# Memory key blocks first: a new order in the opening of an eight-core decoder step

## The chip, the cores and the metric

The kernel runs on the 8 NeuronCores of one Trainium2 chip. Each core owns 128 of the 1,024 prompt positions (with two positions of lead and a halo of 128 positions before them) and one of the eight samples of four positions. The cores run the same program and exchange nothing. The metric is device microseconds of the slowest core, median of the runs.

## The reference, cut to what matters

One inference step of a hybrid decoder with two layers, in float32. Each layer projects the normalised input, mixes tokens (sliding-window attention in layer 0, spatial gating in layer 1), attends into 256 memory tokens, adds the output projection, and then runs a feed-forward part with a causal convolution. What the change touches is the memory's keys and values of a layer and the first projections of layer 0:

```python
def memory_kv(mem, g, w, kg):
    kv = rms_norm(mem, g) @ w                       # (256, 1024) @ (1024, 512)
    mk, mv = jnp.split(kv, 2, axis=-1)
    mk = rms_norm(mk.reshape(n, m, X_HEADS, HEAD_DIM), kg)
    return mk, mv.reshape(n, m, X_HEADS, HEAD_DIM)
...
h = rms_norm(x, p['norm1_g'][i])
z = h @ p['w_in_a'][a]
q, k, v, xq = jnp.split(z, [A_Q, A_Q + A_KV, A_Q + 2 * A_KV], axis=-1)
```

Every core computes the memory's keys and values of both layers for itself.

## The kernel before, in words

All weights come as a stream of units of 128 x 1,024 float32 (512 KB). One unit is one block: eight matmuls, one for each 128 features, that add up in a PSUM bank 128 output features by the columns at hand. Blocks of layer 0 have 136 columns (own positions and sample) for `xq` (two blocks of memory queries) and `q` (six), 264 columns (halo in front) for `k` and `v` (two each), and 256 for the memory's `mk` and `mv` (two each and layer). A float32 matmul shows as two records in the trace. The units land in a ring of 15 places (`RING`); SyncE issues them in the order of `blocks_of_step`, with the other inputs in between (L570 to L592), and from the sixteenth on waits for the unit whose place it takes. Three PSUM banks serve the blocks in turn (`UNIT_BANKS = 3`): block number i uses bank i % 3, and TensorE waits until VectorE has evicted the block three before.

A written-out list of steps, `schedule()`, gives the order of work; each engine walks it and does its own part of each step, in order:

- `project(b)` is a block on TensorE (L721), in two halves `unit` and `rest`; `halves(b, between=...)` puts other steps between the halves; `evict` is VectorE's (`evict`, L1127 for q and xq, L1132 for k and v, L1135 for the memory), which multiplies by the tokens' 1/rms on the way.
- An RMS norm is done around the matmuls: the operand is scaled by its gain alone (`scale` on VectorE, L1248, for x; on GpSimd, L612 for the halo and L616 for the memory tokens), ScalarE squares it (`square`, `square_half`), VectorE adds the eight feature tiles (`x_tree`, L1169 to L1172, or `reduce`, L1186 to L1188), TensorE sums over the partitions (`sum`, L748 to L755), ScalarE takes the root (L994), VectorE the reciprocal (`mul`, L1207 or L1218). `total` is sum, root and mul of one of them. Of q, k, xq and mk the evicted block itself is squared and then multiplied by its own 1/rms (`STT`, L1237).
- Before anything else TensorE does 22 matmuls on a tile of ones (L676).

In the order before, x comes in two halves, then xq 0 and 1, six q, two k, v 0, mk 0 and 1, v 1. The memory tokens come as one transfer (L580) after unit 9. After that, window and memory attention go on in pairs of items (`pair`), each with a block of `mv` or of layer 1's `mk` behind it, the first window scores being L800. The rest is two feed-forward parts and layer 1.

Of the kernel before, what the change touches and what calls it, by code (L numbers as in the profile page):

```python
# [22 lines left out]
ALU = mybir.AluOpType  # L23
# [65 lines left out]
def blocks_of_step():  # L89

    whole = [(0, KD)]
    thirds = [(0, 8), (8, 8), (16, 6)]

    def tiles(kind, l, ts):
        return [(kind, l, t, whole) for t in ts]

    out = tiles("xq", 0, range(2)) + tiles("q", 0, range(NQ)) + tiles("k", 0, range(2))
    out += tiles("v", 0, [0]) + tiles("mk", 0, range(2)) + tiles("v", 0, [1]) + tiles("mv", 0, range(2))
    out += tiles("mk", 1, range(2)) + tiles("mv", 1, range(2))
    for l in range(2):  # L100
# [39 lines left out]
def schedule():  # L140
# [109 lines left out]


    for half in range(2):
        s.append(("square_half", half))
        for k in range(4 * half, 4 * half + 4):
            s.append(("scale", 0, k))
        s.append(("x_tree", half))
    project("xq", 0, 0)
    halves("xq", 0, 1, between=lambda: total("norm", 0))
# [5 lines left out]
    s.append(("ext_fill", "mem", 0))  # L264
    block("q", 0, 1)
    block("q", 0, 2)
    square("q", 0)
    block("q", 0, 3)
    total("q", 0)
    block("q", 0, 4)  # L270
    block("q", 0, 5)
    square("halo")
    reduce("halo")
    square("q", 1)
    project("k", 0, 0)
    total("halo")
    evict("k", 0, 0)
    halves("k", 0, 1, between=lambda: (total("q", 1), square("k", 0)))
    s.append(("ext_fill", "win", 0))
    s.append(("sum", ("k", 0)))  # L280
    s.append(("root", ("k", 0)))
    square("mem")
    evict("k", 0, 1)
    use("k", 0)
    square("k", 1)
    project("v", 0, 0)
    reduce("mem")
    halves("mk", 0, 0, between=lambda: total("k", 1))
    evict("v", 0, 0)
    halves("mk", 0, 1, between=lambda: total("mem"))  # L290
    evict("mk", 0, 0)
    evict("mk", 0, 1)
    square("mk", 0)
    block("v", 0, 1)

# [124 lines left out]
def hybrid_step(nc, d, o, slopes):  # L420
    ctx = ExitStack()
    with ctx:
# [90 lines left out]
        x_landed = [sem(f"x_half{i}_landed") for i in range(2)]  # L513
        halo_landed, mem_landed = [sem(f"halo_half{i}_landed") for i in range(2)], sem("memory_landed")
        first_half_landed = sem("first_half_unit_landed")
# [5 lines left out]
        summed, rooted, normed = sem("sums_of_squares"), sem("roots"), sem("normalised")  # L521
        scaled, halo_scaled, mem_scaled = sem("operand_scaled"), sem("halo_scaled"), sem("memory_scaled")
        v_turned, v_took = sem("v_turned"), sem("v_turned_taken")
# [34 lines left out]
        def _(sp):  # L558
# [9 lines left out]

            half = UNIT // 2
            sp.dma_start(x[:, 0:4], d["x_t"][:, 0:4]).then_inc(x_landed[0], 16)  # L570
            sp.dma_start(w[:, 0, 0:half], d["w"][0][:, 0:half]).then_inc(first_half_landed, 16)
            sp.dma_start(x[:, 4:8], d["x_t"][:, 4:8]).then_inc(x_landed[1], 16)
            sp.dma_start(w[:, 0, half:UNIT], d["w"][0][:, half:UNIT]).then_inc(landed[0], 16)
            for n in range(1, 8):
                load(n)
            load_halo(0)
            load(8)
            load_halo(1)
            load(9)
            sp.dma_start(mem_x[:, :, :], d["mem_t"]).then_inc(mem_landed, 16)  # L580
            load(10)
            sp.dma_start(tables[:, :], d["tables"]).then_inc(tables_landed, 16)
# [15 lines left out]
        def _(pool):  # L598
# [14 lines left out]

            def scale_mem(l):
                for k in range(KD):
                    pool.tensor_scalar(hm[:, l, k, :], mem_x[:, k, :], c(C_GAIN + KD * (4 + l) + k), None, ALU.mult) \  # L616
                        .then_inc(mem_scaled, 1)

            pool.wait_ge(mem_landed, 16)
            scale_mem(0)  # L620
# [3 lines left out]
            scale_mem(1)  # L624

# [46 lines left out]
        def _(pe):  # L672
# [5 lines left out]
            def unit(n, rest=False):  # L678
# [12 lines left out]
                for i, k in enumerate(OUT_ORDER[l] if kind == "out" else range(k0, k0 + kt)):  # L691
# [3 lines left out]
                    if kind in ("mk", "mv"):  # L695
                        if t == 0 and kind == "mk":
                            pe.wait_ge(mem_scaled, KD * l + k + 1)
                        operand = hm[:, l, k, :]
# [229 lines left out]
        def _(act):  # L928
# [9 lines left out]
            def square_half(i):  # L938
                act.wait_ge(x_landed[i], 16)
                act.activation(sq_x[:, 4 * i:4 * i + 4, :], x[:, 4 * i:4 * i + 4, :], ACT.Square).then_inc(halves_squared, 1)  # L940

            def square_x(w, k):
                act.wait_ge(*evicted(*(("out", w // 2, k) if w % 2 else ("down", 0, k))))
# [5 lines left out]
            def square(key):  # L949
# [9 lines left out]
                if key[0] == "mem":  # L959
                    act.wait_ge(mem_landed, 16)  # L960
                    ins = act.activation(sq[:, :, :], mem_x[:, :, :], ACT.Square)
                if key[0] == "xq":
# [120 lines left out]
            def evict(b):  # L1083
# [9 lines left out]
            do = {"square_half": square_half, "square_x": square_x, "square": square, "root": root, "v_take": v_take, "store_v": store_v,  # L1093
                  "mv_turn": mv_turn, "exp": exp, "take": take, "tap2": tap2, "tap0": silu,
# [7 lines left out]
        def _(dve):  # L1102
# [71 lines left out]
            def reduce(key):  # L1174

                dve.wait_ge(squared, nth("square", key))
                if nth("reduce", key) > 1:

                    before = [x[1] for x in STEPS if x[0] == "reduce"][nth("reduce", key) - 2]
                    dve.wait_ge(summed, nth("sum", before))  # L1180
                src = {"halo": sq_halo[:, :, :], "mem": sq[:, :, :], "vg": sq_x[:, 0:6, LEAD:T]}[key[0]]
                if key[0] == "vg":
# [15 lines left out]
            def mul(key):  # L1198
# [20 lines left out]
                if key[0] == "vg":  # L1219
                    for t in range(6):  # L1220
# [141 lines left out]
            def gate_mul(t):  # L1362
# [4 lines left out]
            do = {"half_mul": lambda key: head_keys(key, 0), "evict": evict,  # L1367
                  "add_squares": add_squares, "x_tree": x_tree, "reduce": reduce, "mul": mul, "scale": scale, "ext_fill": ext_fill, "top": top, "pnorm": pnorm,
                  "output": take_output, "tap1": tap1, "tap0": tap0, "gate_sum": gate_sum, "gate_mul": gate_mul}
# [158 lines left out]
```

## Time and profile before

| | us |
|---|---|
| median of 3 runs (lowest, highest) | 406.48 (405.96, 406.61) |
| the profiled execution, its own time | 407.29 |
| its span, slowest core (core 4) | 405.5 |
| spans of the eight cores | 403.3 to 405.5 |
| TensorE busy with matmuls, core 4 | 399.9 (99%) |
| VectorE, ScalarE, GpSimd busy | 163.5, 101.6, 69.9 |
| DMA over the span | 255 GB/s, 103.6 MB |

The span runs from the first to the last instruction of a core; the execution's own time holds 1.8 us around it. A busy TensorE is not one at its peak, as ends of matmuls are modelled; what a stretch holds is better counted in records.

### The profile page before, as it was taken

What the parts mean: (1) busy time and instruction counts of PE and PEld (TensorE: products, weight loads), DVE (VectorE), ACT (ScalarE), POOL (GpSimd) and SP (SyncE); (2) the same over time, 40 slices, a digit from 0 to 9 for tenths busy, and PEclk for the clock granted to TensorE, in tenths of its full rate; (3) what the DMA queues carried; (4) which work ended last, traced back from release to release, by engine and by line L of the source; (5) the groups of instructions that cost most, each with busy time, mean ns of one, the idle gap of its engine ahead of it and who ended that gap; (6) DMA issues with size and microseconds to landing.
All of it is one profiled execution on the core that took longest, in us unless ns stands there. A gap on an engine that the chain in (4) does not pass through costs nothing.

```text
span 405.5 us, 8495 instructions; the slowest of 8 cores (403.3 to 405.5 us)
## 1 busy us (share of the span) xinstructions
PE 399.9 (99%) x3268; PEld 384.1 (95%) x3268; DVE 163.5 (40%) x518; ACT 101.6 (25%) x237; POOL 69.9 (17%) x235
## 2 busy tenths in 40 slices
PE   7999999999999999999999999999999999999997
PEld 7988877889999999999999998999999999999997
DVE  2657887525543333333111155654433333330000
ACT  2223165441232212221000136612422122210000
POOL 1058950000022222222000000000222221220000
DMA  8999999715999999999999996599999999999700
GB/s 203 301 335 323 258 326 289 272 54 148 279 285 313 268 297 289 274 272 270 249 301 301 313 308 221 160 172 286 318 320 282 289 279 304 257 270 260 243 15 15
DMA packets 31848, 103.58 MB, mean 255 GB/s; under 512 B 4000, under 2 KB 5792, under 8 KB 31680
## 3 DMA queue, kind: packets, MB, share of 16 engines
q1 hardware_dynamic: 29088, 100.09, 83.5%
q10 hardware_dynamic: 2720, 2.94, 2.5%
q8 instruction: 27, 0.44, 0.4%
q14 instruction: 13, 0.11, 0.1%
HBM read 100.37 MB, written 2.90 MB: 255 GB/s over the span
## 4 chain that ended last, share of the span: by engine, by line
PE 91%; DMA 5%; SPq 2%; DVE 1%; POOL 1%; issue 0%; ACT 0%; ACTq 0%
PE ps L721 82%; DMA x_halo<-in_x_halo 5%; PE ps L843 1%; PE ps L800 1%; PE ps L896 1%; SPq L564 1%; PE ps L882 1%; PE ps L755 1%; PE ps L814 1%; POOL h L612 1%; PE ps L915 0%; DVE z L1222 0%; DVE rt L1218 0%; PE ps L751 0%; PE ps L777 0%
## 5 line engine op out<-in xcount | busy, mean ns | idle before, releaser
L721 PE MATMUL ps<-h,w 128*128 128x134 f32 (+2 forms) x1824 | 221.0, 282 | 1.7 <-DMA w<-in_w 1.3
L721 PEld LDWEIGHTS ps<-h,w 128*128 128x128 f32 x1824 | 215.1, 190 | 5.9 <-issue 2.2
L721 PE MATMUL ps<-g,w 128*128 128x134 f32 x704 | 81.0, 277 | 0.0
L721 PEld LDWEIGHTS ps<-g,w 128*128 128x128 f32 x704 | 80.8, 189 | 0.0
L1055 ACT ACTIVATE c_buf<-a_buf,cst 128x136 f32<-128x136 f32 x44 | 22.0, 500 | 84.5 <-DVE a_buf L1150 82.8
L652 POOL COPY state_out<-a_buf 128x4 f32<-128x4 f32 x44 | 8.3, 188 | 199.5 <-DVE a_buf L1150 199.5
L1137 DVE TENSOR_TENSOR x<-x,ps 128x134 f32<-128x134 f32 (+1 forms) x32 | 9.4, 294 | 80.2 <-PE ps L721 80.2
L1149 DVE TENSOR_TENSOR a_buf<-ps,factors 128x4 f32<-128x4 f32 x44 | 7.2, 163 | 78.1 <-PE ps L721 77.6
L721 PEld LDWEIGHTS ps<-z,w 128*128 128x128 f32 x256 | 29.9, 190 | 0.5 <-issue 0.5
L721 PE MATMUL ps<-z,w 128*128 128x136 f32 (+1 forms) x256 | 30.3, 279 | 0.0
L659 POOL TENSOR_TENSOR silu_t<-c_buf,factors 128x130 f32<-128x130 f32 x44 | 18.3, 416 | 67.5 <-ACT c_buf L1061 67.5
L721 PE MATMUL ps<-hm,w 128*128 128x256 f32 x128 | 29.4, 380 | 0.0
L721 PEld LDWEIGHTS ps<-hm,w 128*128 128x128 f32 x128 | 23.8, 190 | 3.2 <-issue 0.2
L947 ACT ACTIVATE sq_x<-x 128x134 f32<-128x134 f32 (+1 forms) x24 | 7.6, 315 | 61.4 <-DVE x L1137 61.4
L1061 ACT ACTIVATE c_buf<-c_buf 128x136 f32<-128x136 f32 x44 | 13.9, 316 | 34.6 <-DVE c_buf L1343 34.6
L1337 DVE SCALAR_TENSOR_TENSOR c_buf<-a_buf,cst,c_buf 128x136 f32<-128x136 f32 x44 | 15.8, 360 | 16.5 <-ACT c_buf L1055 16.5
L1343 DVE SCALAR_TENSOR_TENSOR c_buf<-a_buf,cst,c_buf 128x136 f32<-128x136 f32 x44 | 15.8, 360 | 1.6
L1218 DVE RECIPROCAL rt<-rt 128x272 f32<-128x272 f32 (+3 forms) x7 | 13.7, 1956 | 4.8 <-ACT rt L994 4.8
L616 POOL TENSOR_SCALAR hm<-mem_x,cst 128x256 f32<-128x256 f32 x16 | 14.5, 926 | 1.5 <-DMA mem_x<-in_mem_t 1.4
L994 ACT ACTIVATE rt<-ps,cst 128x134 f32<-128x134 f32 (+7 forms) x15 | 7.2, 482 | 28.8 <-PE ps L755 15.5
L1154 DVE TENSOR_TENSOR g<-ps,silu_t 128x134 f32<-128x134 f32 x44 | 12.7, 288 | 4.1 <-POOL silu_t L660 4.1
L1150 DVE TENSOR_TENSOR a_buf<-ps,factors 128x132 f32<-128x132 f32 (+1 forms) x44 | 12.5, 284 | 0.0
(138 smaller groups left out, 269.9 us busy)
## 6 DMA issues: line engine op xcount, KB each, us to landing
w<-in_w SPq DMA_DIRECT2D x169, 512.0 KB, 6.3
w<-in_w SPq DMA_DIRECT2D x16, 384.0 KB, 5.5
mem_x<-in_mem_t SPq DMA_DIRECT2D x1, 1024.0 KB, 21.2
x<-in_x_t SPq DMA_DIRECT2D x2, 272.0 KB, 5.5
out_y<-x ACTq DMA_DIRECT2D x4, 136.0 KB, 2.7
w<-in_w SPq DMA_DIRECT2D x2, 256.0 KB, 7.2
x_halo<-in_x_halo SPq DMA_DIRECT2D x2, 256.0 KB, 17.0
s_mk<-in_s_mk SPq DMA_DIRECT2D x1, 512.0 KB, 12.1
```

What stands on the lines that cost most here:

```text
L616: pool.tensor_scalar(hm[:, l, k, :], mem_x[:, k, :], c(C_GAIN + KD * (4 + l) + k), None, ALU.mult) \
L652: pool.tensor_copy(state_out[:, l, f], tails).then_inc(st_copied, 1)
L659: pool.tensor_tensor(out[:, 0:LIVE - TS], cc[:, 0:LIVE - TS], rstd[:, 2 * l + 1, LEAD:T - TS], ALU.mult)
L721: ins = pe.matmul(unit_out(b), w[:, n % RING, (k - k0) * P:(k - k0 + 1) * P], operand, start=(k0 + i == 0), stop=(k0 + i == end))
L1055: act.activation(c_buf[:, fl % 2, :], a_buf[:, fl % 2, 2:2 + T], ACT.Identity, bias=c(at + 3), scale=c(at + 2)) \
L1061: act.activation(c_buf[:, fl % 2, :], c_buf[:, fl % 2, :], ACT.Silu).then_inc(silued, 1)
L1137: ins = TT(x[:, t, cols], x[:, t, cols], src, ALU.add)
L1150: ins = TT(ab[:, at:BODY], src[:, 0:BODY - at], rstd[:, 2 * l + 1, at:BODY], ALU.mult)
L1154: ins = TT(g[:, t, :], src, silu_t[:, fl % 2, :], ALU.mult)
L1218: own_step(dve.reciprocal(r, r))
L1337: STT(out=cc, in0=ab[:, 1:1 + T], scalar=c(at + 1), in1=cc, op0=ALU.mult, op1=ALU.add).then_inc(tapped1, 1)
L1343: STT(out=cc, in0=ab[:, 0:T], scalar=c(at), in1=cc, op0=ALU.mult, op1=ALU.add).then_inc(tapped, 1)
```

## The change

Layer 0's two mk blocks go from after v 0 to the front of the stream, ahead of xq. The memory tokens come in four quarters of 256 KB: the first ahead of everything, the others between the halves of unit 0 and after them; x follows after unit 1. VectorE instead of GpSimd scales the tokens for layer 0; ScalarE squares them in two halves, and VectorE adds the squares half by half ahead of the scaling of x. The order of the blocks behind is now xq 0 and 1, q 0 to 2, k 0 and 1, q 3 to 5, v 0 and 1. The halo is squared and reduced between q 1 and the eviction of q 2, and the sums of q and k stand between halves of other blocks. The halo's transfers are issued after units 5 and 6 instead of 7 and 8. GpSimd scales the tokens for layer 1 after the window biases, as before.

```diff
-    out = tiles("xq", 0, range(2)) + tiles("q", 0, range(NQ)) + tiles("k", 0, range(2))
-    out += tiles("v", 0, [0]) + tiles("mk", 0, range(2)) + tiles("v", 0, [1]) + tiles("mv", 0, range(2))
+    out = tiles("mk", 0, range(2)) + tiles("xq", 0, range(2)) + tiles("q", 0, range(3)) + tiles("k", 0, range(2))
+    out += tiles("q", 0, range(3, NQ)) + tiles("v", 0, range(2)) + tiles("mv", 0, range(2))
...
+    for half in range(2):
+        s.append(("square_mem", half))
+        for k in range(4 * half, 4 * half + 4):
+            s.append(("scale_mem", k))
+    reduce("mem")
     for half in range(2):
         s.append(("square_half", half))
         for k in range(4 * half, 4 * half + 4):
             s.append(("scale", 0, k))
         s.append(("x_tree", half))
+    project("mk", 0, 0)
+    halves("mk", 0, 1, between=lambda: total("mem"))
+    evict("mk", 0, 0)
+    evict("mk", 0, 1)
     project("xq", 0, 0)
     halves("xq", 0, 1, between=lambda: total("norm", 0))
...
     block("q", 0, 1)
+    square("halo")
+    reduce("halo")
     block("q", 0, 2)
     square("q", 0)
-    block("q", 0, 3)
-    total("q", 0)
-    block("q", 0, 4)
+    halves("k", 0, 0, between=lambda: total("q", 0))
+    halves("k", 0, 1, between=lambda: total("halo"))
+    evict("k", 0, 0)
+    evict("k", 0, 1)
+    square("k", 0)
+    halves("q", 0, 3, between=lambda: total("k", 0))
+    evict("q", 0, 3)
+    square("k", 1)
+    halves("q", 0, 4, between=lambda: total("k", 1))
+    evict("q", 0, 4)
     block("q", 0, 5)
...
+            load_mem(0)
+            sp.dma_start(w[:, 0, 0:half], d["w"][0][:, 0:half]).then_inc(first_half_landed, 16)
+            load_mem(1)
+            load_mem(2)
+            sp.dma_start(w[:, 0, half:UNIT], d["w"][0][:, half:UNIT]).then_inc(landed[0], 16)
+            load_mem(3)
+            load(1)
             sp.dma_start(x[:, 0:4], d["x_t"][:, 0:4]).then_inc(x_landed[0], 16)
...
+            def scale_mem(k):
+                dve.wait_ge(mem_landed[k // 2], 16)
+                dve.tensor_scalar(hm[:, 0, k, :], mem_x[:, k, :], c(C_GAIN + KD * 4 + k), None, ALU.mult).then_inc(mem_scaled[0], 1)
...
+                if key[0] == "mem":
+                    for i in range(2):
+                        a = 4 * i
+                        dve.wait_ge(mem_half_squared, i + 1)
+                        own_step(TT(sq[:, a:a + 2, :], sq[:, a:a + 2, :], sq[:, a + 2:a + 4, :], ALU.add))
+                        own_step(TT(sq[:, a, :], sq[:, a, :], sq[:, a + 1, :], ALU.add))
+                    TT(sq_sum[:, 0:N_MEM], sq[:, 0, :], sq[:, 4, :], ALU.add).then_inc(reduced, 1)
+                    return
```

## Rows read from the trace of the kernel before

**Rows 1.** Cores: span and granted clock, slowest and quickest.
```profile
core 4: 405.5 us, clock 1.000
core 7: 403.3 us, clock 1.000
```
**Rows 2.** Windows, core 4: PE, PEld, DVE, ACT, POOL busy, clock, DMA.
```profile
120.00:200.00 80.00, 80.00 (x698) 80.00 (x697) 25.97 (x100) 16.14 (x40) 17.56 (x79) 1.00 0.98 281
```
**Rows 3.** Order of time, TensorE of core 7: start, us, instruction, count.
```profile
28.43 0.38 PE L751 MATMUL ps<-sq_sum,ones 128*128 128x128 f32 x2
```
**Rows 4.** Order of time, TensorE of core 4.
```profile
8.04 1.09 PE L721 MATMUL ps<-h,w 128*128 128x136 f32 x8
10.38 2.42 PE L721 MATMUL ps<-h,w 128*128 128x136 f32 x16 [1.25 <-DMA w<-in_w]
12.63 0.40 PE L748 MATMUL ps<-sq_x,ones 128*128 128x136 f32 x2
...
15.75 0.70 PE L755 MATMUL ps<-sq_s,halves 128*128 128x272 f32 x2
...
29.48 1.26 PE L721 MATMUL ps<-h,w 128*128 128x264 f32 x4 [0.40 <-POOL h L612]
30.59 0.39 PE L751 MATMUL ps<-sq_sum,ones 128*128 128x128 f32 x2
```
**Rows 5.** Chain that ended last, core 4: start, us, what.
```profile
8.40 18.58 DMA x_halo<-in_x_halo
...
50.57 1.06 PE ps L800 x8
...
53.56 3.46 PE ps L721 x16
...
98.10 12.97 PE ps L721 x112
```
**Rows 6.** Order of time, SyncE of core 4: units 1 to 7.
```profile
2.63 4.49 SPq L564 DMA_DIRECT2D w<-in_w  x7
```
**Rows 7.** DMA issues, core 4, units 1 and 2: us from issue to landing.
```profile
w<-in_w SPq DMA_DIRECT2D x1, 512.0 KB, 8.9
w<-in_w SPq DMA_DIRECT2D x1, 512.0 KB, 9.7
```
**Rows 8.** DMA issues, core 7, unit 1.
```profile
w<-in_w SPq DMA_DIRECT2D x1, 512.0 KB, 7.3
```
**Rows 9.** Order of time, VectorE of core 4.
```profile
9.78 0.89 DVE L1248 TENSOR_SCALAR h<-x,cst 128x136 f32<-128x136 f32 x4 [3.77 <-DMA x<-in_x_t]
10.59 0.44 DVE L1169 TENSOR_TENSOR sq_x<-sq_x 128x272 f32<-128x272 f32 x1
...
11.39 0.30 DVE L1172 TENSOR_TENSOR sq_x<-sq_x 128x136 f32<-128x136 f32 x1
...
19.88 0.61 DVE L1127 TENSOR_TENSOR z<-ps,factors 128x136 f32<-128x136 f32 x2
...
28.17 0.69 DVE L1186 TENSOR_TENSOR sq_halo<-sq_halo 128x512 f32<-128x512 f32 x1 [1.01 <-ACT sq_halo L958]
...
29.41 0.41 DVE L1188 TENSOR_TENSOR sq_sum<-sq_halo 128x128 f32<-128x128 f32 x1
...
43.56 0.50 DVE L1188 TENSOR_TENSOR sq_sum<-sq 128x256 f32<-128x256 f32 x1
...
47.30 1.75 DVE L1207 RECIPROCAL mem_rstd<-rt 128x256 f32<-128x256 f32 x1 [0.65 <-ACT rt L994]
49.16 0.76 DVE L1135 TENSOR_TENSOR mem_k<-ps,mem_rstd 128x256 f32<-128x256 f32 x2
...
56.05 0.62 DVE L1312 TENSOR_SCALAR s_exp<-s_exp,st 128x256 f32<-128x256 f32 x2
```
**Rows 10.** Order of time, ScalarE of core 4.
```profile
20.61 0.54 ACT L969 ACTIVATE sq_s<-z 128x408 f32<-128x408 f32 x1 [3.63 <-DVE z L1127]
...
27.09 1.06 ACT L958 ACTIVATE sq_halo<-x_halo 128x1024 f32<-128x1024 f32 x1 [3.75 <-DMA x_halo<-in_x_halo]
```

More of the change, by code:

```diff
@@ L265, in schedule @@
     block("q", 0, 1)
+    square("halo")
+    reduce("halo")
     block("q", 0, 2)
     square("q", 0)
-    block("q", 0, 3)
-    total("q", 0)
-    block("q", 0, 4)
+    halves("k", 0, 0, between=lambda: total("q", 0))
[8 more added lines that the diff above has]
+    evict("q", 0, 4)
     block("q", 0, 5)
-    square("halo")
-    reduce("halo")
     square("q", 1)
[L275 to L278, printed above, removed]
+    square("mk", 0)
+    halves("v", 0, 0, between=lambda: total("q", 1))
+    evict("v", 0, 0)
+    block("v", 0, 1)
     s.append(("ext_fill", "win", 0))
[L280 to L294, printed above, removed]
     pair(0, "mv", 0, 0, first=[("sum", ("mk", 0)), ("root", ("mk", 0)), ("v_turn",)], then=[("half_mul", ("mk", 0))])
@@ L513, in hybrid_step @@
         x_landed = [sem(f"x_half{i}_landed") for i in range(2)]
-        halo_landed, mem_landed = [sem(f"halo_half{i}_landed") for i in range(2)], sem("memory_landed")
+        halo_landed, mem_landed = [sem(f"halo_half{i}_landed") for i in range(2)], \
+            [sem(f"memory_quarter{i}_landed") for i in range(4)]
         first_half_landed = sem("first_half_unit_landed")
@@ L521, in hybrid_step @@
         summed, rooted, normed = sem("sums_of_squares"), sem("roots"), sem("normalised")
-        scaled, halo_scaled, mem_scaled = sem("operand_scaled"), sem("halo_scaled"), sem("memory_scaled")
+        scaled, halo_scaled = sem("operand_scaled"), sem("halo_scaled")
+        mem_scaled = [sem(f"memory_scaled{l}") for l in range(2)]
+        mem_half_squared = sem("memory_first_half_squared")
         v_turned, v_took = sem("v_turned"), sem("v_turned_taken")
@@ L569, in _, with load_mem @@
             half = UNIT // 2
+            def load_mem(i):
+                sp.dma_start(mem_x[:, 2 * i:2 * i + 2], d["mem_t"][:, 2 * i:2 * i + 2]).then_inc(mem_landed[i], 16)
+            load_mem(0)
[5 more added lines that the diff above has]
+            load(1)
             sp.dma_start(x[:, 0:4], d["x_t"][:, 0:4]).then_inc(x_landed[0], 16)
-            sp.dma_start(w[:, 0, 0:half], d["w"][0][:, 0:half]).then_inc(first_half_landed, 16)
             sp.dma_start(x[:, 4:8], d["x_t"][:, 4:8]).then_inc(x_landed[1], 16)
-            sp.dma_start(w[:, 0, half:UNIT], d["w"][0][:, half:UNIT]).then_inc(landed[0], 16)
-            for n in range(1, 8):
+            for n in range(2, 6):
                 load(n)
             load_halo(0)
-            load(8)
+            load(6)
             load_halo(1)
-            load(9)
-            sp.dma_start(mem_x[:, :, :], d["mem_t"]).then_inc(mem_landed, 16)
-            load(10)
+            for n in range(7, 11):
+                load(n)
             sp.dma_start(tables[:, :], d["tables"]).then_inc(tables_landed, 16)
@@ L612, in _ @@
                 pool.tensor_scalar(h[:, k, 0:HALO], x_halo[:, k, :], c(C_GAIN + k), None, ALU.mult).then_inc(halo_scaled, 1)
[L614 to L620, printed above, removed]
             pool.wait_ge(tables_landed, 16)
@@ L623, in _ @@
                 pool.tensor_scalar(bias[:, head, :], nd_p, float(slopes[head]), 1.0, ALU.mult, ALU.mult).then_inc(biased, 1)
-            scale_mem(1)
+            for i in range(4):
+                pool.wait_ge(mem_landed[i], 16)
+            for k in range(KD):
+                pool.tensor_scalar(hm[:, 1, k, :], mem_x[:, k, :], c(C_GAIN + KD * 5 + k), None, ALU.mult) \
+                    .then_inc(mem_scaled[1], 1)
             pool.wait_ge(late_landed, N_LATE)
@@ L696, in unit @@
                         if t == 0 and kind == "mk":
-                            pe.wait_ge(mem_scaled, KD * l + k + 1)
+                            pe.wait_ge(mem_scaled[l], k + 1)
                         operand = hm[:, l, k, :]
@@ L940, in square_half, with square_mem @@
                 act.activation(sq_x[:, 4 * i:4 * i + 4, :], x[:, 4 * i:4 * i + 4, :], ACT.Square).then_inc(halves_squared, 1)
+            def square_mem(half):
+                ks = slice(4 * half, 4 * half + 4)
+                for i in (2 * half, 2 * half + 1):
+                    act.wait_ge(mem_landed[i], 16)
+                act.activation(sq[:, ks, :], mem_x[:, ks, :], ACT.Square).then_inc(mem_half_squared, 1)
             def square_x(w, k):
@@ L958, in square @@
                     ins = act.activation(sq_halo[:, :, :], x_halo[:, :, :], ACT.Square)
-                if key[0] == "mem":
-                    act.wait_ge(mem_landed, 16)
-                    ins = act.activation(sq[:, :, :], mem_x[:, :, :], ACT.Square)
                 if key[0] == "xq":
@@ L1091, in evict @@
                     store(o["state"][l], state_out[:, l])
-            do = {"square_half": square_half, "square_x": square_x, "square": square, "root": root, "v_take": v_take, "store_v": store_v,
+            do = {"square_half": square_half, "square_mem": square_mem, "square_x": square_x, "square": square, "root": root, "v_take": v_take, "store_v": store_v,
                   "mv_turn": mv_turn, "exp": exp, "take": take, "tap2": tap2, "tap0": silu,
@@ L1180, in reduce @@
                     dve.wait_ge(summed, nth("sum", before))
-                src = {"halo": sq_halo[:, :, :], "mem": sq[:, :, :], "vg": sq_x[:, 0:6, LEAD:T]}[key[0]]
+                src = {"halo": sq_halo[:, :, :], "vg": sq_x[:, 0:6, LEAD:T]}[key[0]]
                 if key[0] == "vg":
@@ L1367, in _ @@
             do = {"half_mul": lambda key: head_keys(key, 0), "evict": evict,
-                  "add_squares": add_squares, "x_tree": x_tree, "reduce": reduce, "mul": mul, "scale": scale, "ext_fill": ext_fill, "top": top, "pnorm": pnorm,
+                  "add_squares": add_squares, "x_tree": x_tree, "reduce": reduce, "mul": mul, "scale_mem": scale_mem, "scale": scale, "ext_fill": ext_fill, "top": top, "pnorm": pnorm,
                   "output": take_output, "tap1": tap1, "tap0": tap0, "gate_sum": gate_sum, "gate_mul": gate_mul}
```

## The prediction, on record before the result

> **What bounds the kernel now.** I read the spans of the eight cores first. TensorE works almost without a gap once the opening is over [rows 2], so only its idle time can change, and the cores show where that lies: core 7 ends 2.2 us before core 4 [rows 1], and it reached the sum of the halo's squares, which stands in the middle of the first key block, at 28.43 us where core 4 reached it at 30.59 us [rows 3, 4]. The lead of 2.16 us made in the opening is the whole lead at the end: a microsecond of idle TensorE in the opening is a microsecond of the span.
>
> Second, the order of time on TensorE of core 4 [rows 4], with prices from the chain that ended last [rows 5]. 112 records of 136 columns took 12.97 us, 0.116 us each, so a block (16 records) of 136 columns costs 1.85 us. 16 records of 256 columns took 3.46 us; by columns, 264 cost 3.56. A sum of squares is two records: 0.23 us for 136 columns (norm 0), 0.46 for 272 (xq), 0.69 for 408 (q), 0.43 for 256 (mem), 0.45 for 264 (k), 0.22 for 128 (halo). From the first real matmul at 8.04 to the halo's sum at 30.59 are 22.55 us; the work there is 8 x 1.85 + 3.56 + 0.23 + 0.46 + 0.69 = 19.74, so 2.81 us were idle. Its main parts are the 1.4 us up to 10.38, where the second half of the first weight unit is late, and about 1 us around 29.48, where the last halo tiles are late: the halo's second half landed at 8.40 + 18.58 = 26.98 us [rows 5] and GpSimd scaled it after that. From 30.59 to the first window scores at 50.57 are 19.98 us; the work (k 3.56, two v 7.12, two mk 6.92, sums 0.22 + 0.69 + 0.90 + 0.43) is 19.84. Idle before: 2.81 + 0.14 = 2.95 us. The blocks and sums ahead of the first scores (6 q, 2 xq, 2 k, 2 v, 2 mk) are the same set after the change, so the change is worth the difference of idle time up to those scores.
>
> Third, the queue of SyncE with the landings [rows 6 to 8]. Unit 1 was issued at 2.63 us and landed 8.9 later, at 11.5, with 1,568 KB asked for by then. Unit 2, issued one issue later (7 issues in 4.49 us begin 0.48 apart at first, so at 3.1), landed at 12.8 with 2,080 KB.
>
> **What the change moves.** It puts 1,024 KB of memory tokens in front, and weights and x behind them. The bytes ahead of the halo's second half are 5,664 KB in both orders (before: x 544, nine units, halo 512; after: tokens 1,024, x 544, seven units, halo 512), so I keep its landing at 27.0. The fourth token quarter ends at 1,536 KB, 32 KB short of unit 1's place before: I put it at M = 11.4 us. The unit of the second mk block ends at 2,048 KB: 12.7. Between 1,568 KB at 11.5 and 5,664 KB at 27.0 are 264 KB per us; by that rate x is whole (2,592 KB) near 15.4, and the unit of k 0 (6,176 KB) lands near 28.9. Issue time is no limit: the fourth quarter is the sixth issue, near 3.1.
>
> Now the walk, core 4. The opening's 22 spare matmuls stay, so real work still starts at 8.04. The last tiles of mk 0 wait for the fourth quarter: VectorE wakes 0.1 after M, two scalings of 256 columns take 0.62 [rows 9], the last tile's matmul 0.43, so mk 0 ends at M + 1.15 = 12.55. It holds 3.46 of work: **idle 1.05**. Its successor starts when unit 1 is there, 12.75: **idle 0.2**.
>
> The token sum stands between the halves of mk 1, and VectorE must first reduce the squares. ScalarE squares 1,024 elements in 1.06 [rows 10], done 1.2 after M, in time. VectorE starts the reduction at M + 0.6. A halving step of 512 columns and one of 256 together take 29.41 - 28.17 = 1.24, twice, then the last addition 0.50 [rows 9]: ready at M + 3.6, and TensorE, done with the first half at 12.75 + 1.73 = 14.48, waits to 15.05: **idle 0.57**. Sum, second half and xq 0 follow: 15.05 + 0.43 + 1.73 + 1.85 = 19.06.
>
> Next is xq 1, block 3, which needs bank 0, that of mk 0. There mk 0 has to be evicted, and in VectorE's order ahead of that eviction stand the reduction (free at M + 3.55), the two halves of x (four scalings 10.59 - 9.78 = 0.81, two tree steps 11.39 - 10.59 = 0.80, twice, and 0.30: 3.52 in all; the second half is due at M + 5.2 = 16.6, and x lies there), the token reciprocal with its hand-over (49.16 - 47.30 = 1.86) and the eviction, 0.4 [rows 9]. M + 3.55 + 3.52 + 1.86 + 0.4 = M + 9.33: TensorE starts xq 1 at S = 20.75 us, not 19.06: **idle 1.69**. This is the largest new wait: before, the x half had nothing ahead of it on VectorE and no bank was due until three blocks later. Queued behind it are norm 0's reciprocal and both xq evictions, so every later step moves with S.
>
> From S: half a block 0.93, then norm 0's sum. From that sum's start to xq's sum took 15.75 - 12.63 = 3.12 before [rows 4], TensorE's work in between is 3.01: **idle 0.1**. Block q 2 is done at S + 8.2 = 28.95, just as the unit of k 0 arrives, and half of k 0 at S + 10.0. There stands the sum of q 0, for which ScalarE has to square q 0 to q 2, and q 2's eviction now stands behind the halo's reduction. In the old order from norm 0's sum to the eviction of q 1 ran 19.88 - 12.63 = 7.25; so q 1's eviction ends at S + 0.93 + 7.25 + 0.3 = S + 8.48, the halo's three steps take 29.41 - 28.17 + 0.41 = 1.65, the eviction 0.3, the squares 0.54 with hand-overs of 0.1 on both sides [rows 9, 10]: S + 11.2. **Idle 1.2.** The halo itself lands well before (26.98 + 1.06 is under S + 8.48 = 29.2), and GpSimd has scaled it by 30, ahead of k 0's second half at S + 13: the old wait of 1 us for it is gone. After that k 0's sum waits about **0.1**, and each further eviction leads its bank by over 1 us.
>
> Idle after: 1.05 + 0.2 + 0.57 + 1.69 + 0.1 + 1.2 + 0.1 = 4.9 us, against 2.95. **The change costs 2.0 us.** What it gives is the start's 1.4 us wait (paid again as 1.25) and the halo's 1 us; what it takes are the 3.5 us in which TensorE waits for VectorE. The eight token scalings taken from GpSimd cost nothing there: its later scaling for layer 1 ends earlier than before. The profiled execution took 407.29 us and would take 409.3; it is 0.8 above the median of the runs, 406.48, to which I add the same 2.0: 408.4 us (I round down, since a median run has a slightly quicker slowest core).
>
> The prices are those of the same operations, good to about 0.5 us over the whole chain of VectorE. The unknown is M, and each microsecond of it moves all behind it by one. From below: core 7 had unit 1 at 2.63 + 7.3 = 9.9 [rows 8], so M 9.8 and a loss of 0.4. From above, 1.5 later than taken: a loss of 3.5.
>
> The Trainium skill speaks against quarters. The row says: units 1 and 2, issued 0.48 apart, landed 1.3 us apart, which is 512 KB at full rate with no fixed time between them [rows 6, 7]. The Trainium skill, DMA: Bandwidth & Descriptors, sections "Anatomy of one DMA" and "Bandwidth", gives each transfer some 2.0 us fixed and asks for 1 MiB apiece; four quarters would by it pay four such times for one, an estimated 6 us later, and the sum would be some 8 us of loss. The trace does not bear it out for transfers queued behind each other, and the sum goes without it.
>
> **The rivals.** (1) Faster: the opening's transfers run at the rate they show once going. If M were 8.6 instead of 11.4, all of the walk behind M comes 2.8 earlier, and the change gains 0.8: 405.7 us or less. It decides at M = 9.4. For it: some cores had unit 1 1.6 us earlier than core 4. Against: none of the two shown had it before 9.9, and the slowest of eight cores sets the time. (2) No change: M near 9.4 to 10.2 on the slowest core, or VectorE's small operations overlapping by a microsecond in all: 406.5. (3) Slower still: the pieces do not overlap. If each of the three further quarters costs a microsecond of its own, M is 14.4 and the time 411.4; it decides from M = 13 on, and against it stand the 1.3 us between units 1 and 2 [rows 6, 7]. (4) The change does not do what it says would mean that the old halo wait remains; by the walk it has 3 us of room, and it would add 1 us.
>
> **How the numbers follow.** About 0.2% (0.8 us) is what a measurement here tells from no change. Forecast: slower by 0.8 to 3.5 us, 407.3 to 410, chance 0.70, likeliest 408.4. Rival 3 with 4: 0.05. Rival 2: 0.14. Rival 1: 0.11. Slower 0.75, same 0.14, faster 0.11. The range goes from 406.2, which leaves out rival 1 and a little of rival 2, to 410.2.
>
> **What would show it.** In the changed profile: mk 0's last tiles near 12 us; TensorE idle over 1 us just ahead of the second xq block and released by VectorE's eviction of the first key block; again about 1 us ahead of the sum of q 0, released by ScalarE's squares behind q 2's eviction; no wait for the halo at GpSimd's scaling; the first window scores near 52.5 us instead of 50.57. I am wrong if the fourth quarter lands before 10 us on all cores, or if xq 1 starts without waiting for VectorE.

## The result, and the profile after

The changed kernel took 410.1 us (409.98 to 410.15) beside 406.52 us for the kernel before: a ratio of 1.0092 [1.0076, 1.0107], slower by 3.6 us. The forecast was slower by 2.0 us, to 408.4. So the sign was right, and the size was 1.6 us short. In some executions, many of them of the changed kernels, some cores had a mean granted clock of 0.94 or less and the time was 430 us or more; every time and ratio below is of the other executions.

The profiled execution took 410.04 us. The spans and clocks after of cores 2, 4, 5 and 7, the columns as in [rows 1]:

```profile
core 2: 408.3 us, clock 1.000
core 4: 407.4 us, clock 1.000
core 5: 406.4 us, clock 1.000
core 7: 407.7 us, clock 1.000
```

A window of core 4 far behind the opening, the columns as in [rows 2]:

```profile
120.00:200.00 80.00, 80.00 (x698) 80.00 (x697) 26.65 (x103) 16.77 (x42) 18.44 (x83) 1.00 0.90 280
```

The window has the same 698 records as in [rows 2]: nothing is lost there. Core 4, the slowest before, went from 405.5 to 407.4; the slowest is now core 2, and core 7, the quickest before [rows 1], lost 4.4 us. The loss was made in the opening: from the first window scores to the end of the span a core took 354.95 to 355.09 us before and 354.99 to 355.32 after. TensorE of core 4 in order of time (start, us, instruction, count, idle time before and what ended it), which answers to [rows 4]:

```profile
7.63 2.76 PE L731 MATMUL ps<-hm,w 128*128 128x256 f32 x12
12.02 1.13 PE L731 MATMUL ps<-hm,w 128*128 128x256 f32 x4 [1.63 <-DVE hm L1263]
13.65 1.99 PE L731 MATMUL ps<-hm,w 128*128 128x256 f32 x8 [0.50 <-DMA w<-in_w]
15.48 0.59 PE L761 MATMUL ps<-sq_sum,ones 128*128 128x256 f32 x2
15.91 1.89 PE L731 MATMUL ps<-hm,w 128*128 128x256 f32 x8
17.64 2.02 PE L731 MATMUL ps<-h,w 128*128 128x136 f32 x16
20.61 1.19 PE L731 MATMUL ps<-h,w 128*128 128x136 f32 x8 [0.96 <-DVE mem_k L1148]
...
24.77 0.70 PE L765 MATMUL ps<-sq_s,halves 128*128 128x272 f32 x2
25.30 5.65 PE L731 MATMUL ps<-h,w 128*128 128x136 f32 x40
31.59 0.92 PE L765 MATMUL ps<-sq_s,halves 128*128 128x408 f32 x2 [0.64 <-ACT sq_s L982]
```

The first key block stops for the last token quarter, the second for its weights. The second xq block (20.61) waits until VectorE has evicted the first key block from the bank it needs, and the sum of q 0 (31.59) waits for ScalarE's squares. What held the second xq block is read from the chain that ended last, core 4 (start, us, what), which answers to [rows 5]:

```profile
3.10 8.48 DMA mem_x<-in_mem_t
...
11.61 0.62 DVE hm L1263 x2
12.23 0.61 DVE sq L1194
...
14.94 0.80 DVE h L1274 x4
...
18.37 1.67 DVE mem_rstd L1229
...
20.14 0.44 DVE mem_k L1148
...
20.61 1.19 PE ps L731 x8
...
29.20 0.61 DVE sq_halo L1208
...
30.50 0.30 DVE z L1140
...
30.91 0.55 ACT sq_s L982
```

From the landing at 3.10 + 8.48 = 11.58 VectorE works without a pause: scale the last tokens, add the squares, scale x and add its squares, token reciprocal, eviction. The halo's squares (29.20) stand ahead of the eviction (30.50) that ScalarE needs.

Now the walk, as forecast for core 4 and as measured on it:

| step, core 4 | forecast us | measured us |
|---|---|---|
| the last token quarter lands (M) | 11.4 | 11.58 |
| second key block starts | 12.75 | 13.65 |
| sum of the token squares | 15.05 | 15.48 |
| second xq block (S) | 20.75 | 20.61 |
| sum of xq | 24.8 | 24.77 |
| sum of q 0 | 31.95 | 31.59 |
| first window scores | 52.55 | 52.41 |
| span | 407.5 | 407.4 |

On the core for which it was made it held within 0.5 us at all but one step. The time is not core 4's, however, and the other cores lost more than core 4 did.

### The profile page after: what moved, and what is told of

Its sections match the earlier page's. It is cut to its first block, busy times and chain, and to the rows that moved or that the text cites. A ratio compares the mean times of both kernels' runs of the same rounds, so it can differ in the third digit from the quotient of the medians.

```text
span 408.3 us, 8504 instructions; the slowest of 8 cores (406.4 to 408.3 us)
## 1 busy us (share of the span) xinstructions
PE 401.5 (98%) x3268; PEld 384.7 (94%) x3268; DVE 165.4 (41%) x528; ACT 101.7 (25%) x238; POOL 60.3 (15%) x227
## 3 DMA queue, kind: packets, MB, share of 16 engines
q10 hardware_dynamic: 2720, 2.94, 2.4%
## 4 chain that ended last, share of the span: by engine, by line
PE 91%; DVE 4%; DMA 2%; ACT 1%; SPq 1%; issue 0%; ACTq 0%; DVEq 0%
PE ps L731 82%; DMA mem_x<-in_mem_t 2%; PE ps L853 1%; PE ps L765 1%; PE ps L810 1%; PE ps L906 1%; PE ps L892 1%; DVE rt L1240 1%; PE ps L824 1%; PE ps L925 0%; DVE h L1274 0%; DVE mem_rstd L1229 0%; DVE z L1244 0%; DVE sq L1194 0%; SPq L577 0%
## 5 line engine op out<-in xcount | busy, mean ns | idle before, releaser
L1274 DVE TENSOR_SCALAR h<-x,cst 128x136 f32<-128x136 f32 (+1 forms) x32 | 8.8, 290 | 1.0
## 6 DMA issues: line engine op xcount, KB each, us to landing
x<-in_x_t SPq DMA_DIRECT2D x2, 272.0 KB, 11.4
```

Of the source, the lines that this page charges most:

```text
L1274: dve.tensor_scalar(h[:, k, HALO + cols.start:HALO + cols.stop], x[:, k, cols], c(C_GAIN + KD * (0, 2, 1, 3)[w] + k), None, ALU.mult) \
```

## The experiments

The theory, from the profile after: the loss has two parts, waits behind VectorE (the bank of the first key block, and the halo ahead of q 2's eviction) and a later start, since the last token quarter lands later than the second weight unit did. Rivals: the waits stand beside other waits and give nothing back when removed; or it is the end of the first key block that counts, whichever transfer comes last; or the keys amid the queries are to blame. The experiments ran on other chips, each beside the kernel before, whose medians there were 407.0 to 407.2 us.

To separate the parts I take two numbers of each core: when the gating transfer is there, and how long it is from that to the first window scores (the path). The gate is the landing of weight unit 1 before, and after it is M, read from VectorE's start on the last tokens, which comes within 0.03 us of the landing. Means over eight cores of each profiled execution, us:

| kernel | gate, mean (latest) | path, mean | first scores, mean (latest) | ratio to before |
|---|---|---|---|---|
| before | 10.79 (11.5) | 38.47 | 49.27 (50.49) | |
| before again | 10.67 (11.4) | 38.45 | 49.12 (50.15) | |
| before, halo earlier | 11.04 | 38.47 | 49.51 (49.88) | 1.0002 [0.9983, 1.0021] |
| after | 11.38 (12.20) | 40.97 | 52.35 (53.25) | 1.0092 [1.0076, 1.0107] |
| after again | 12.00 (13.53) | 41.15 | 53.15 (54.33) | 1.0100 [1.0078, 1.0122] |
| halo late | 11.72 (12.72) | 40.21 | 51.93 (53.57) | 1.0069 [1.0036, 1.0102] |
| four banks | 11.72 (12.75) | 39.60 | 51.32 (52.59) | 1.0074 [1.0047, 1.0100] |
| four banks, halo late | 11.69 (12.73) | 38.78 | 50.47 (52.67) | 1.0045 [1.0023, 1.0067] |
| old order of q and k | 11.42 (12.11) | 41.14 | 52.56 (53.29) | 1.0108 [1.0065, 1.0151] |
| tokens first | other gate | | 52.44 (54.42) | 1.0091 [1.0045, 1.0137] |
| tokens whole | other gate | | 51.65 (53.74) | one time, 410.44 us |
| whole, four banks, halo late, more spares | other gate | | 50.27 (51.10) | 1.0022 [1.0008, 1.0036] |
| halves, four banks, halo late | other gate | | 50.47 (51.33) | 408.41 and 408.87 us |

**Halo late.** The halo's squares go behind q 2's eviction and squares.

```diff
     block("q", 0, 1)
-    square("halo")
-    reduce("halo")
     block("q", 0, 2)
     square("q", 0)
+    square("halo")
+    reduce("halo")
```

> The changed kernel with one edit: the halo is squared and reduced after the eviction of q 2 and the squares of q 0 to 2, not ahead of them. Theory (VectorE's order sets the waits): the wait of 0.8 to 0.9 us ahead of the sum of q 0 goes, nothing takes its place, and the time falls from 410.1 to about 409.2 us. Rival (the loss is the late tokens alone, later waits close up with each other): the sum of q 0 comes earlier but the sum of the halo or of k 0 waits instead, and the time stays at 410.1.

TensorE of core 4 in that kernel: the wait ahead of the second xq block is still there, the one ahead of the sum of q 0 is gone.

```profile
21.15 1.19 PE L731 MATMUL ps<-h,w 128*128 128x136 f32 x8 [1.08 <-DVE mem_k L1148]
...
31.32 0.85 PE L765 MATMUL ps<-sq_s,halves 128*128 128x408 f32 x2
```

The path falls from 41.06 (the mean of *after* and *after again*) to 40.21: 0.85 us given back. The halo's place in VectorE's order was a cost. The path shows it, and the time alone would not: the interval of 1.0069 overlaps that of 1.0092.

**Four banks.** The first four blocks get a PSUM bank each, so that the second xq block waits for no eviction.

```diff
-BANKS = [(i % UNIT_BANKS, i // UNIT_BANKS) for i in range(len(BLOCKS))]
+BANKS = []
+_uses = {}
+for _i in range(len(BLOCKS)):
+    _bank = (0, 1, 2, 4)[_i] if _i < 4 else (_i - 1) % UNIT_BANKS
+    BANKS.append((_bank, _uses.get(_bank, 0)))
+    _uses[_bank] = _uses.get(_bank, 0) + 1
...
```

> The changed kernel with one edit: the fourth block, xq 1, writes to a PSUM bank of its own that is idle in the opening, so that it needs no eviction of mk 0. Theory: the 1.1 to 1.4 us of idle TensorE ahead of xq 1 go, a wait of 0.2 us at the sum of xq comes, the sum of q 0 keeps its place behind the sum of xq and comes 1.4 us earlier: 408.7 us. Rival (norm 0's reciprocal and the evictions of xq stand behind the same VectorE work, so the wait only moves to the sum of xq): the gain is under 0.4 us, 409.8.

TensorE of core 4: both xq blocks run through (24 records before the sum), and the other wait stays.

```profile
16.98 2.94 PE L736 MATMUL ps<-h,w 128*128 128x136 f32 x24
19.76 0.40 PE L763 MATMUL ps<-sq_x,ones 128*128 128x136 f32 x2
...
29.80 0.92 PE L770 MATMUL ps<-sq_s,halves 128*128 128x408 f32 x2 [0.70 <-ACT sq_s L987]
```

The path is 1.46 us shorter than after's, about what the theory said. The bank wait was real and the larger of the two. The time gained less, 1.0074 against 1.0092, some 0.7 us where 1.4 was expected, and the intervals overlap; the gate was 11.72 here and 11.38 in the profile of after.

**Four banks and halo late.** Both edits.

> Both edits of the two kernels before together. Theory: the gains add up to 2.3 us, 407.8 us, and about 1.3 us of the loss is left, which is the late tokens and the wait for their sum. Rival: the second edit gives nothing once the first is made (or the reverse), 408.7 to 409.2.

TensorE of core 4, now with neither wait:

```profile
18.36 2.94 PE L736 MATMUL ps<-h,w 128*128 128x136 f32 x24
...
30.29 0.85 PE L770 MATMUL ps<-sq_s,halves 128*128 128x408 f32 x2
```

The path falls by 2.28, and the two alone give 0.85 + 1.46 = 2.31: they add, and here the time shows it as well, as the interval lies clear of after's. The path, 38.78, is 0.3 us over the kernel before. What is left is the later gate, 11.69 against 10.7 to 11.0, and the time is still 1.0045 of before. (One core of this profile lost 1.5 us more to its clock; see the end.)

**Tokens first.** All four quarters ahead of both halves of weight unit 0.

```diff
-            load_mem(0)
+            for i in range(4):
+                load_mem(i)
             sp.dma_start(w[:, 0, 0:half], d["w"][0][:, 0:half]).then_inc(first_half_landed, 16)
-            load_mem(1)
-            load_mem(2)
             sp.dma_start(w[:, 0, half:UNIT], d["w"][0][:, half:UNIT]).then_inc(landed[0], 16)
-            load_mem(3)
```

> The changed kernel with one edit: all four token quarters are issued ahead of the two halves of the first weight unit. The last quarter then ends at 1,024 KB instead of 1,536, and the first unit at 1,536. Theory (the landing of the last quarter sets VectorE's chain and by it xq 1): the last quarter is there 1.0 to 1.3 us earlier, mk 0 ends 0.3 us later, xq 1 begins 1.0 us earlier: 409.1 us. Rival (what counts is when TensorE ends mk 0): 0.3 us slower, 410.4.

The first matmuls of cores 1 and 3 (24 records are one key block and half of the next):

```profile
11.55 7.13 PE L729 MATMUL ps<-hm,w 128*128 128x256 f32 x24 [3.21 <-DMA w<-in_w]
...
10.66 5.45 PE L729 MATMUL ps<-hm,w 128*128 128x256 f32 x24 [2.35 <-DMA w<-in_w]
```

Now TensorE waits for weights instead of tokens. The ratio is as after's, but it can't decide between theory and rival: on four cores (1, 4, 6 and 7) the clock fell behind that wait, and the first scores came at 53.7 us on their mean, against 51.1 on the four others. Counted from the landing of the second half of unit 0, those four took 40.8 us, about what after takes from M. So the last of the bytes that the first key block needs counts, whichever transfer it is; that the order gains nothing is not shown.

**The kernel before again**, unchanged, to see how far landings repeat.

> The kernel before, unchanged, for a second look at its landings. Both theories: its own time. Where the loss beyond the forecast lies in the landing of the tokens, unit 1 (1,568 KB) is again there by 9.9 to 11.5 us on all cores, half a microsecond ahead of the last token quarter (1,536 KB) of the changed kernel; where that difference was chance, the two landings have the same mean within 0.3 us.

406.92 us; unit 1 landed at 10.67 on the mean of its cores, 10.79 the first time. The gate of before repeats within 0.4 us over three profiles (the third is *before, halo earlier*, which has the same transfers up to unit 5).

**The kernel after again**, unchanged.

> The changed kernel, unchanged, beside the kernel before on this chip. Theory (the loss is idle TensorE in the opening, counted from the last quarter's landing): the first window scores come 40.9 us after VectorE's last token scaling on every core, whatever the landing is; 0.9% slower. Rival (part of the loss lies behind the opening): the spans of the cores do not follow the start of the scores.

411.04 to 411.51 us. Counted from M the first scores came after 40.77 to 41.75 us, where 40.9 was expected on every core, and from there to the end of the span every core took 354.98 or 354.99: nothing of the loss lies behind the opening. M was 12.00 on the mean, 13.53 on the latest core; six profiles of kernels with this order of transfers (after twice, halo late, both with four banks, old order) give 11.65. The lateness of the gate is not one execution's accident, and it is about 0.8 us over the mean of before's three profiles, 10.83.

**Tokens whole.** One transfer of 1,024 KB, then unit 0's two halves.

```diff
-            load_mem(0)
+            sp.dma_start(mem_x[:, :, :], d["mem_t"]).then_inc(mem_landed[0], 16)
```

(The three other `load_mem` calls fall away, and one semaphore serves all the tokens.)

> As the kernel with all tokens first, but the tokens are one transfer of 1,024 KB instead of four of 256. Theory (bytes ahead of a transfer set its landing, pieces cost nothing): the second half of unit 0 lands as there, at 9.5 to 12.2 us, TensorE starts as there, and the time is the same within 0.3%, 410 to 411. Rival (each piece pays a fixed time, as the Trainium skill's page on DMA has it): that half lands 2 us or more earlier and the time falls by as much.

The second half of unit 0 ends at the same 1,536 KB as in *tokens first*. It landed at 10.3 on the mean here (9.2 to 11.5) and at 10.9 there (9.5 to 12.2). The tokens themselves, 1,024 KB, were there at 8.2 in one piece and at 9.3 in four. So four pieces instead of one cost 0.6 us at 1,536 KB and 1.1 us at 1,024 KB, neither nothing, as the theory had it, nor 2 us, as the rival had it. The cores of one execution spread over 2 to 3 us, but *31 spare matmuls* below, with the tokens whole again, repeats the two landings at 10.35 and 8.2.

**Before, halo earlier.** The one edit of the queue that the change makes behind the opening, alone: the halo's transfers after units 5 and 6.

```diff
-            for n in range(1, 8):
+            for n in range(1, 6):
                 load(n)
             load_halo(0)
-            load(8)
+            load(6)
             load_halo(1)
-            load(9)
+            for n in range(7, 10):
+                load(n)
```

> The kernel before with one part of the change alone: the halo's transfers are issued after units 5 and 6 instead of 7 and 8. Theory (on some cores k 0 waits for the halo, and units 6 and 7 have a microsecond to spare): the wait of 0 to 1 us goes, 0.3 to 0.6 us less for the slowest core, 406.0 against 406.5. Rival (the stream is short of bytes everywhere in the opening): TensorE waits for unit 6 or 7 instead, no change or slower.

No difference: 407.0 us, 1.0002. First scores came at 49.51 on the mean, 49.27 and 49.12 without the edit; only the latest core comes earlier (49.88 against 50.49 and 50.15). From the sum of q 0 to the halo's sum is 7.61 us on a core that does not wait. In the first profile of before core 4 took 8.40, three others 7.83 to 8.20 and the rest 7.61: 0.25 us of halo wait on the mean, not 1. With the halo earlier three cores still take 8.07 to 8.57, now for unit 7, as the rival said: on core 5 it landed at 24.37 and TensorE stood still for 0.72 us until 24.46. So the edit moves the wait to other bytes, and does not price the halo alone.

**Old order of q and k.** The memory's key blocks first, then all six q blocks, then k and v, with the halo's squares after q 5. The list of steps follows the order of blocks:

```diff
-    out = tiles("mk", 0, range(2)) + tiles("xq", 0, range(2)) + tiles("q", 0, range(3)) + tiles("k", 0, range(2))
-    out += tiles("q", 0, range(3, NQ)) + tiles("v", 0, range(2)) + tiles("mv", 0, range(2))
+    out = tiles("mk", 0, range(2)) + tiles("xq", 0, range(2)) + tiles("q", 0, range(NQ)) + tiles("k", 0, range(2))
+    out += tiles("v", 0, range(2)) + tiles("mv", 0, range(2))
...
```

> The changed kernel with its second part undone: the mk blocks and tokens stay first, but all six q stand ahead of k 0 again and the halo is reduced after q 5, as in the kernel before. Theory: the sum of q 0 stands where VectorE has nothing ahead of it but three evictions, as before, its wait of 0.8 to 0.9 us goes; counted from norm 0's sum the first window scores come 29.7 us later instead of 30.9, and the time is 1.1 us under the changed kernel's, 0.6% over before. Rival (keys amid the queries are what hides the halo and keeps VectorE's later work in time): the scores come no earlier than in the changed kernel, 0.9% over before.

TensorE of core 5: the sum of q 0 waits no more, but the first scores do, for the normalised second key block.

```profile
30.31 0.85 PE L768 MATMUL ps<-sq_s,halves 128*128 128x408 f32 x2
...
52.06 1.13 PE L813 MATMUL ps<-k_all,z 64*128 64x256 f32 x8 [1.16 <-DVE k_all L1262]
```

The path is 41.14, as after's. With the memory's key blocks gone from behind v 0, nothing covers the normalising of k any more: the keys amid the queries are no loss of their own, they pay for the move, as the rival said.

**Whole, four banks, halo late.** The two edits that shorten the path, and the tokens as one transfer.

> The changed kernel with the tokens as one transfer ahead of unit 0, the fourth block in a bank of its own, and the halo reduced behind the eviction of q 2. Theory: 0.9 us (halo) and 0.5 to 1.4 us (bank) come off the kernel with the tokens whole, 408.2 us, still over before, since TensorE starts with the first unit's second half at 9.2 to 11.5. Rival (what is left is not idle time of the opening): no less than 409.4.

None of its executions gives a time to set beside the others. In the profiled one cores 0, 6 and 7, at a clock of 1.000, had spans of 404.7, 404.6 and 405.6, near those of before; core 1, at a clock of 0.996, had 408.3.

**The same with 31 spare matmuls** on ones in place of 22, so that TensorE stays busy until the first weights are there.

```diff
-            for _ in range(22):
+            for _ in range(31):
                 pe.matmul(ps[:, B_STAT, 0:P], ones[:, :], ones[:, :], start=True, stop=True)
```

> The kernel just before with 31 instead of 22 spare matmuls ahead of the first block, so that TensorE is busy to about 10 us. If TensorE's idle stretch ahead of the first block is what lets the granted clock fall on single cores, no core shows a clock under 1.000 and the slowest core gains up to 1.7 us: 407.5. If the clock falls for another reason, cores at 0.996 are seen as before, and the longer start costs up to 0.5 us.

408.04 us, 1.0022 [1.0008, 1.0036], with all cores between 404.6 and 406.1 at a clock of 0.999 or 1.000. TensorE of core 4 goes over from the spares to the key blocks without a stop:

```profile
10.85 5.34 PE L733 MATMUL ps<-hm,w 128*128 128x256 f32 x24
```

No core shows a lower clock, as expected, but 407.5 was not reached: it is the best version of the new order, and still 0.9 us over the kernel before. First scores come 1.0 us later than there (50.27 against 49.3 over three profiles). The bytes are not late here (unit 0 whole at 10.35), but TensorE has no block to begin with ahead of them: it starts its first block at 10.20 on the mean core, where the kernel before starts at 8.13, and makes up only half of that by waiting less behind it.

**Halves, four banks, halo late.** The tokens in two halves of 512 KB on either side of unit 0, and 25 spares.

```diff
-            load_mem(0)
+            sp.dma_start(mem_x[:, 0:4], d["mem_t"][:, 0:4]).then_inc(mem_landed[0], 16)
             sp.dma_start(w[:, 0, 0:half], d["w"][0][:, 0:half]).then_inc(first_half_landed, 16)
-            load_mem(1)
-            load_mem(2)
             sp.dma_start(w[:, 0, half:UNIT], d["w"][0][:, half:UNIT]).then_inc(landed[0], 16)
-            load_mem(3)
+            sp.dma_start(mem_x[:, 4:8], d["mem_t"][:, 4:8]).then_inc(mem_landed[2], 16)
...
```

> As the kernel with 31 spare matmuls, but the tokens come as two transfers of 512 KB, one ahead of unit 0 and one behind it, and there are 25 spare matmuls. Theory (the landing of the last tokens sets the opening, and VectorE no longer does): the first half block fills the time to the second token half, which lands near 10.9 us on the mean core and under 12 on the slowest; the first window scores come 0.5 to 1.0 us earlier, and the time is that of the kernel before within 0.2%, 407.2. Rival (the opening is paid by the bytes whichever way they are cut): no gain on that kernel, 0.2% over before.

408.41 and 408.87 us, with the second token half there from 9.45 to 12.45, 11.3 on the mean, where 10.9 and under 12 were expected. The first scores, 50.47, are as in *four banks, halo late* and 0.2 us behind *31 spare matmuls*: no gain, as the rival said. No version of the new order beat the kernel before.

## Why the prediction had the sign and missed the size

**What held.** Idle TensorE in the opening is the span: first scores came 3.08 and 4.03 us later on the mean of cores in the two pairs of profiles, 3.55 together, where the time grew by 3.6 us and, on the second chip, by 1.0100, 4.1 us. The waits behind VectorE came where the walk had put them, with the releasers it had named, and core 4 came out 0.1 us from its forecast span. Their sum was priced at 1.69 + 1.2 = 2.9 us and the edits gave back 1.46 and 0.85, so 2.3. The halo is scaled in time: on core 2 GpSimd starts at 23.76 and has finished at 28.42, where the walk allowed 30. Of the rivals, the opening's transfers were not at full rate (1), M did not come early (2), and it was not at 14.4 either (3): its latest was 13.53.

**What failed.** The step that failed is this: "The fourth token quarter ends at 1,536 KB, 32 KB short of unit 1's place before: I put it at M = 11.4 us." It took the bytes ahead of a transfer to set its landing, and so made the gate 0.1 us earlier than core 4 had it in before. The runs show it later: +0.59 and +1.33 us on the mean core in the two pairs, 0.96 together. The term was mis-sized by about 1.1 us. And the bytes ahead do not set the landing: the transfer that ends at 1,536 KB landed at 11.65 us (the last quarter, six profiles), 11.3 (the second half in *halves*), 10.9 (unit 0 in *tokens first*) and 10.3 (unit 0 in *tokens whole*), each on the mean of eight cores. I had also taken the gate of before from core 4 [rows 7], which with 8.9 us had the slowest of its landings. The latest core was at 12.20 and 13.53 after, where it had the longest span, and at 11.5 and 11.4 before. The loss of 3.6 us lies just past the band of 0.8 to 3.5 that was given 0.70, and 410.1 is inside the whole range by 0.1 us; that it is still inside is luck, as the range allowed for a late M on core 4 and for no error of the path.

**The second miss** is the baseline of the path. I put about 1 us of halo wait into the 2.95 us of idle time before, from core 4, and let the change give it back on every core. It was 0.8 us on core 4 and 0.25 on the mean core (*before, halo earlier*). Core 4's path was 38.96 us, the mean core's 38.47: 0.5 us that the mean core had not lost, and so could not get back. Measured from mean to mean, the path grew by 2.50 and 2.70 us, where the walk gave 2.19 (41.15 less 38.96). Landing 1.1 and path 0.4 make 1.5, from 2.06 to 3.55.

**A smaller one**: unit 1 was put at 12.75; on core 4 the second key block started at 13.65. It moved the sum of the token squares by 0.4 us and nothing behind it, since the second xq block was held by VectorE until 20.61 anyway. The halo's sum of the kernel before stands behind the first key block and not in its middle, as the prediction's own sum of 19.74 us counts it.

**Why the quarter lands late** is open in part. The cut of the tokens bears on it. These are mean rates of the first 10 us, mean of eight cores:

| kernels | tokens in the opening | GB/s |
|---|---|---|
| before, before again, before with the halo earlier | none | 193, 192, 187 |
| the six with the order of after | four quarters | 168 to 177 |
| tokens first | four quarters | 175 |
| halves | two halves | 175 |
| tokens whole, and the two later kernels with them whole | one transfer | 202 to 203 |

*Tokens first* and *tokens whole* differ in the cut alone, by 28 GB/s; they ran on two chips, but *after again* (171) and *tokens whole* (203) ran on one. In the two pairs after lacks 16 and 21 GB/s beside before, which is 0.16 and 0.21 MB in 10 us: an estimated 0.5 and 0.7 us at the some 320 GB/s that core 4 of before shows from 10 to 11 us (below), of the 0.59 and 1.33 us by which the gate was later. Why cut tokens are slower, and what the rest is, is not shown. The Trainium skill, DMA: Bandwidth & Descriptors, section "Anatomy of one DMA", fits some 2.0 us fixed to each transfer issued by GpSimd; carried over to these, which SyncE issues, three more pieces would cost an estimated 6 us. The 0.6 and 1.1 us measured here speak against that for transfers queued behind each other. What the trace shows besides is a stretch of low rate. These are the rates of core 4 of the kernel before in 40 equal slices of the first 13 us (GB/s):

```profile
GB/s 0 0 0 0 0 60 94 214 337 318 247 268 115 79 132 77 76 88 148 220 231 319 338 360 360 394 378 347 321 410 366 277 353 366 290 214 315 391 353 315
```

And the same of the kernel after:

```profile
GB/s 0 0 0 0 0 57 147 103 110 170 143 63 176 202 223 314 258 299 321 359 378 366 303 246 189 126 107 76 95 126 76 158 378 290 246 325 314 266 273 306
```

Both have some 2 us at 76 to 158 GB/s, before from 3.9 us and after from 8.1 us, and after starts more slowly as well. In 13 us the hardware queue moved 2.94 MB before and 2.43 MB after. Other cores have such a stretch too, at other times; what sets it is not shown.

## What to carry to other kernels

When the first work of a kernel waits for a transfer, read the landing of that transfer on all cores and in more than one execution: a row of the slowest core holds its own bad luck, and a change is not paid for by taking that away. Do not take the bytes ahead of a transfer for its landing when the order or the cut of the transfers changes. Put on an in-order engine ahead of an eviction only what can't stand behind it; or give the first blocks a bank each: both costs were seen by counting the engine's instructions, and both came back when undone. A move that takes a block away from behind another one also takes away the cover of what went on under it.

## What the runs showed of the hardware that was not expected

The granted clock fell on some cores in the opening, after TensorE had stood idle. Core 5 of *after again* waited 2.40 us for weights until 12.89; its windows of 1 us (columns as in [rows 2]) show the clock behind that wait:

```profile
12.00:13.00 1.00, 0.11 (x1) 0.11 (x2) 0.00 (x0) 0.00 (x0) 0.00 (x0) 1.00 0.96 316
13.00:14.00 1.00, 1.00 (x3) 0.83 (x4) 0.47 (x2) 0.41 (x1) 0.00 (x0) 0.61 1.02 330
14.00:15.00 1.00, 1.00 (x4) 0.76 (x3) 0.96 (x3) 0.64 (x1) 0.00 (x0) 0.50 0.95 354
15.00:16.00 1.00, 1.00 (x4) 0.81 (x3) 0.93 (x3) 0.41 (x1) 0.00 (x0) 0.50 0.90 315
...
17.00:18.00 1.00, 1.00 (x7) 0.87 (x6) 1.00 (x5) 0.98 (x2) 0.00 (x0) 1.00 1.09 360
```

0.50 is the lower level, 1.2 of 2.4 GHz, and 0.61 a slice that has both; the first slice has one matmul and the clock still full, then three slices hold three or four records of the seven that the last one holds. The price is seen in *tokens first* above: the same 24 records took 5.45 us on core 3 and 7.13 on core 1. Not each wait brought it: core 3 kept its clock after 2.35 us, and core 7 of that kernel lost it after 2.25. Where a wait for VectorE comes behind it, it is hidden: core 5 of *after again* had a path of 40.80, no longer than others. Where none does, it isn't: in *four banks, halo late* core 1, at a mean clock of 0.996, had a path of 40.15 beside 38.6 on the mean of the others. With nine spare matmuls more no core fell (*31 spare matmuls*). The Trainium skill, TensorE: Matmul & The Clock Gate, section "Part 1: The HAM clock gate (the "warmup" mystery)", says that the gate follows how busy TensorE has been and has two states, half and full; the 0.50 and 1.00 here agree. The profile of after itself has 1.000 on every core, so this is no part of its 410.04 us.

The other surprise is the spread: the same transfer of the same program landed between 10.2 and 13.5 us on the 16 cores of two executions (by VectorE's start on it), issued at 3.1 us on 15 of them.
